# Attention values and softmax sums in separate PSUM banks: column halves of TensorE in place of values with a block of ones

### Which function is being tuned?

```python
s = concat([q @ k_ctx, where(mask, q @ k_band, -1e30), sink_logit])   # one softmax over all three
p = softmax(s)
out = p[ctx] @ v_ctx + p[band] @ v_band
```

### What does the change do?

The values of one key/value head are kept once: `vb` (8 blocks) and `cvb` (4 blocks), keys by 128 channels. Each tile's values matmuls become four with 64 output columns each: the values for head 0 to partitions 0 to 63 and for head 1 to partitions 64 to 127 of one bank, then the ones of `onesb` for head 0 and head 1 in the same way into the next bank. So group `("O", l, c, th, 0)` holds both heads' outputs and `("O", l, c, th, 1)` both heads' sums, each on the partitions where it is wanted. VectorE does one 128x512 copy and one 128x512 `tensor_scalar` in place of two of each on 64 partitions, and the copy comes first. The sink table has 4 columns, one per pair of heads, in place of 8. GpSimd's four memsets for the ones go, its four context transfers become one of the same rows at full width, and its eight copies become two.

```diff
-    vaug = abf(28672, [128, 4, 8, 128])
-    cvaug = abf(36864, [128, 4, 4, 128])
+    vb = abf(28672, [128, 8, 128])
+    cvb = abf(30720, [128, 4, 128])
...
     def pe_values(pe, l, gi):
...
+        pe.wait_ge(consts, "ones")
         if kind == "ctx":
-            pe.wait_ge(ones_ok, (l, "ctx", 1))
             pe.wait_ge(cv_in, l)
...
-            pe.wait_ge(vaug_ok, (l, 1))
+            pe.wait_ge(vb_ok, (l, 1))
...
-        for e_ in range(2):
-            group = ("O", l, c, th, e_)
+        vv = (cvb if kind == "ctx" else vb)[:, kb, g * 64:(g + 1) * 64]
+        for i, lhs in enumerate((vv, onesb[:, 0:64])):
+            group = ("O", l, c, th, i)
             if ti == 0:
-                pe_bank(pe, group, 4 + (2 * (c * 2 + th) + e_) % 3)
-            vv = cvaug[:, g * 2 + e_, kb, :] if kind == "ctx" else vaug[:, g * 2 + e_, kb, :]
-            ins = pe.matmul(PG(group)[:, q0:q1], vv, pt[gi % NPT][:, e_, 0:q1 - q0], start=(ti == 0), stop=(ti == ntl - 1))
-            ins.then_inc(pv_done, (l, gi, e_))
+                pe_bank(pe, group, 4 + (2 * (c * 2 + th) + i) % 3)
+            for e_ in range(2):
+                ins = pe.matmul(PG(group)[64 * e_:64 * e_ + 64, q0:q1], lhs, pt[gi % NPT][:, e_, 0:q1 - q0],
+                                start=(ti == 0), stop=(ti == ntl - 1))
+            ins.then_inc(pv_done, (l, gi, i))
...
-                for e_ in range(2):
-                    group = ("O", l, c, th, e_)
-                    own = slice(e_ * 64, e_ * 64 + 64)
-                    oth = slice(64 - e_ * 64, 128 - e_ * 64)
-                    ps = PG(group)
-                    dve.wait_ge(pv_done, (l, gi, e_))
-                    dve.tensor_scalar(rd[own, :], ps[oth, :], esink[own, l, 2 * c + e_:2 * c + e_ + 1], ALU.add).then_inc(rd_ok, (l, c, th, e_))
-                    dve.tensor_copy(ob[own, :], ps[own, :]).then_inc(by_dve, group)
-                dve.wait_ge(rd_ok, (l, c, th, 1))
-                dve.reciprocal(rd, rd).then_inc(rd_ok, (l, c, th, 2))
-                dve.wait_ge(rd_ok, (l, c, th, 2))
+                for i in range(2):
+                    group = ("O", l, c, th, i)
+                    dve.wait_ge(pv_done, (l, gi, i))
+                    if i == 0:
+                        dve.tensor_copy(ob, PG(group)).then_inc(by_dve, group)
+                    else:
+                        dve.tensor_scalar(rd, PG(group), esink[:, l, c:c + 1], ALU.add).then_inc(by_dve, group)
                 dve.wait_ge(by_dve, ("O", l, c, th, 1))
+                dve.reciprocal(rd, rd).then_inc(rd_ok, (l, c, th))
+                dve.wait_ge(rd_ok, (l, c, th))
+                dve.wait_ge(by_dve, ("O", l, c, th, 0))
                 dve.tensor_tensor(attnT[:, c, tsl(th)], ob, rd, ALU.mult).then_inc(attn_ok, (l, c, th))
...
-            for e_ in range(2):
-                pool.memset(cvaug[:, e_::2, :, 64 - 64 * e_:128 - 64 * e_], 1.0).then_inc(ones_ok, (l, "ctx", e_))
-            for e_ in range(2):
-                pool.memset(vaug[:, e_::2, :, 64 - 64 * e_:128 - 64 * e_], 1.0).then_inc(ones_ok, (l, "band", e_))
...
-            for g in range(2):
-                for e_ in range(2):
-                    pool.dma_start(cvaug[:, g * 2 + e_, :, e_ * 64:(e_ + 1) * 64],
-                                   cv_d[l][:, g * 64:(g + 1) * 64].rearrange("(k p) n -> p k n", p=128)).then_inc(cv_in, l)
+            pool.dma_start(cvb, cv_d[l].rearrange("(k p) n -> p k n", p=128)).then_inc(cv_in, l)
...
-                for g in range(2):
-                    for e_ in range(2):
-                        ins = pool.tensor_copy(vaug[:, g * 2 + e_, th * 4:(th + 1) * 4, e_ * 64:(e_ + 1) * 64],
-                                               vtok[:, th * 4:(th + 1) * 4, g * 64:(g + 1) * 64])
-                ins.then_inc(vaug_ok, (l, th))
+                pool.tensor_copy(vb[:, th * 4:(th + 1) * 4, :], vtok[:, th * 4:(th + 1) * 4, :]).then_inc(vb_ok, (l, th))
```

More of the change, by code:

```diff
@@ L33 @@
                ("cb", 4), ("clg", 4), ("clb", 4), ("bm", 24), ("l1g", 8), ("l1b", 8), ("fcw", 132),
-               ("fcb", 44), ("l2g", 8), ("l2b", 8), ("sink", 8)]:
+               ("fcb", 44), ("l2g", 8), ("l2b", 8), ("sink", 4)]:
     _VOFF[_n] = _o
@@ L268, in build_program @@
     lrudg = sb("lrudg", [128, 16, 128], BF16)
-    esink = sb("esink", [128, DEPTH, 8], F32)
+    esink = sb("esink", [128, DEPTH, 4], F32)
     fin = sb("fin", [128, 32], F32)
@@ L440, in build_program @@
     pads = sig("pads")
-    ones_ok = sig("ones_ok")
-    vaug_ok = sig("vaug_ok")
+    vb_ok = sig("vb_ok")
     rope_ok = sig("rope_ok")
@@ L970, in act_prepare @@
             act.activation(derl[:, l, 8:16], V(l, "llam", 0, 8), AF.Exp, scale=-1.0).then_inc(pre_act, (l, "exp"))
-            act.activation(esink[:, l, :], V(l, "sink", 0, 8), AF.Exp).then_inc(pre_act, (l, "sink"))
+            act.activation(esink[:, l, :], V(l, "sink", 0, 4), AF.Exp).then_inc(pre_act, (l, "sink"))
         for l in range(DEPTH):
@@ L1825, in _prep_shared @@
         put("l2b", _fm(f(inp["ln2_b"])[l]))
-        put("sink", np.broadcast_to(f(inp["attn_sink"])[l][None, :], (128, 8)))
+        put("sink", np.repeat(f(inp["attn_sink"])[l].reshape(4, 2).T, 64, axis=0))
     sh["vecs"] = vec
```

### What does the profiler show before the change?

One profiled execution on the slowest core, in us unless ns is written; L12 is line 12 of the kernel. 1 busy time (PEld: TensorE's weight loads), 2 busy tenths in 40 slices (PEclk: granted clock), 3 DMA queues, 4 the chain that ended last, 5 costly groups with the idle time before them and its releaser, 6 DMA issues.

```text
span 1338.2 us, 18890 instructions; the slowest of 8 cores (1330.7 to 1338.2 us)
## 1 busy us (share of the span) xinstructions
PE 1175.3 (88%) x6469; PEld 537.9 (40%) x6578; DVE 815.8 (61%) x1145; ACT 705.3 (53%) x852; POOL 212.3 (16%) x239
## 2 busy tenths in 40 slices
PE   3298869989997899999997887998999799999994
PEld 3143334434443344444443333443444334444443
DVE  2083665766655887771279575675654688786144
ACT  2317657766236665442363775775623666553253
POOL 1231010010000133340015001010000023333000
PEclk8598989999998899999999998998999899999997
DMA  9989941551783066557058982345096315543002
GB/s 209 157 119 221 164 76 36 106 113 30 153 183 75 1 104 113 95 92 119 2 109 103 243 130 53 75 95 114 2 209 137 63 27 111 108 84 65 1 12 115
DMA packets 66892, 134.59 MB, mean 101 GB/s; under 512 B 11568, under 2 KB 46832, under 8 KB 62960
## 3 DMA queue, kind: packets, MB, share of 16 engines
q0 software_dynamic: 45328, 95.10, 44.0%
q1 hardware_dynamic: 21472, 38.28, 9.9%
HBM read 204.40 MB, written 14.71 MB: 164 GB/s over the span
## 4 chain that ended last, share of the span: by engine, by line
PE 69%; DVE 12%; issue 7%; DMA 6%; ACT 6%; DVEq 0%; POOL 0%; ACTq 0%; POOLq 0%
PE ps L141 69%; ACT sb_arena L147 4%; DVE sb_xT L150 4%; DMA sb_wsl<-w_mod 3%; DVE sb_arena L150 3%; DMA sb_wsl<-w_in_ext 2%; DVE sb_arena L162 1%; ACT L147 1%; DVE sb_arena L168 1%; DVE sb_xT L156 1%; DVE sb_arena L156 1%; PE ps L144 1%; DMA sb_wsl<-wts 1%; DVE sb_arena L165 1%; DVE sb_arena L153 0%
## 5 line engine op out<-in xcount | busy, mean ns | idle before, releaser
L141 PE MATMUL ps<-sb_hT,sb_wsl 128*128 128x512 bf16 x2690 | 618.4, 384 | 33.8 <-DMA sb_wsl<-w_in_ext 14.1
L141 PEld LDWEIGHTS ps<-sb_hT,sb_wsl 128*128 128x128 bf16 x2752 | 270.7, 99 | 369.0 <-issue 56.8
L156 DVE SCALAR_TENSOR_TENSOR sb_arena<-ps,sb_vecs,sb_arena 128x1020 f32<-128x1020 f32 x176 | 220.1, 1273 | 48.1 <-ACT sb_arena L147 48.1
L147 ACT ACTIVATE sb_arena<-ps,sb_vecs 128x1024 f32<-128x1024 f32 x104 | 123.5, 1189 | 156.4 <-PE ps L141 72.3
L147 ACT ACTIVATE sb_arena<-sb_xT 128x512 bf16<-128x512 f32 x128 | 73.3, 621 | 132.0 <-DVE sb_xT L156 112.9
L141 PE MATMUL ps<-sb_arena 128*128 128x512 bf16 (+6 forms) x591 | 118.9, 337 | 24.5 <-ACT sb_arena L147 15.4
L147 ACT ACTIVATE sb_arena<-ps 128x512 f32<-128x512 f32 (+4 forms) x140 | 87.9, 647 | 76.0 <-PE ps L141 67.2
L147 ACT ACTIVATE sb_arena<-ps,sb_hbm 128x512 f32<-128x512 f32 x96 | 65.6, 688 | 116.9 <-PE ps L141 112.9
L156 DVE SCALAR_TENSOR_TENSOR sb_xT<-ps,sb_der,sb_xT 128x512 f32<-128x512 f32 x64 | 47.8, 749 | 128.2 <-PE ps L141 123.1
L174 POOL DMA_DIRECT2D sb_wsl<-wts x63 | 35.1, 557 | 513.0 <-PE ps L141 513.0
L150 DVE TENSOR_TENSOR sb_xT<-sb_xT,sb_arena 128x512 f32<-128x512 f32 x160 | 103.6, 686 | 20.4 <-ACT sb_arena L147 14.1
(11 more groups left out here) (112 smaller groups left out, 1250.2 us busy)
## 6 DMA issues: line engine op xcount, KB each, us to landing
sb_wsl<-wts POOLq DMA_DIRECT2D x30, 1024.0 KB, 9.4
sb_wsl<-w_mod POOLq DMA_DIRECT2D x24, 1024.0 KB, 17.1
sb_wsl<-wts POOLq DMA_DIRECT2D x24, 768.0 KB, 10.1
sb_upad<-sb_confT SPq DMA_DIRECT2D x128, 71.3 KB, 2.1
xk<-sb_xT SPq DMA_DIRECT2D x16, 512.0 KB, 19.2
sb_xT<-xk SPq DMA_DIRECT2D x16, 512.0 KB, 12.6
sb_arena<-wts POOLq DMA_DIRECT2D x8, 704.0 KB, 12.8
sb_wsl<-wts POOLq DMA_DIRECT2D x8, 704.0 KB, 7.8
```

The lines of the kernel that those rows point to most:

```text
L141: return Ins(self.e and self.e.matmul(out, lhsT, rhs, start=start, stop=stop))
L147: return Ins(self.e and self.e.activation(out=out, in_=in_, func=func, **kw))
L156: return Ins(self.e and self.e.scalar_tensor_tensor(out=out, in0=in0, scalar=scalar, in1=in1, op0=op0, op1=op1))
```

### How long did it take before?

| | |
|---|---|
| median of the runs | 1342.61 us (1341.64 to 1343.84) |
| profiled execution, own time | 1339.8 us |
| its span on the slowest core (core 2) | 1338.2 us; the eight cores 1330.7 to 1338.2 us |
| mean granted TensorE clock, core 2 | 0.952 |
| TensorE busy | 88% |
| VectorE, ScalarE, GpSimd busy | 61%, 53%, 16% |

### What was expected?

TensorE was taken to pace attention's groups, with VectorE's two last groups on the path once a layer. Ends -4.0 us plus loads +1.0 gave -3.0, so 1339.6 us on the median; range 1335 to 1347.5 us.

### Did it help?

About level: a run takes 0.27% less time than it did.

| | before | after |
|---|---|---|
| median of the runs | 1342.61 us | 1338.49 us (lowest 1337.3) |
| ratio of the runs, 95% interval | | 0.9973, 0.9964 to 0.9983 |
| profiled execution, slowest core's span | 1338.2 us (core 2) | 1337.0 us (core 6) |
| TensorE, VectorE busy, 108 to 184 us, the slowest core | 66.7, 45.3 us | 72.7, 37.3 us |

The change makes the kernel 0.27% faster, 3.6 us (0.0027 x 1342.6). The forecast was 3.0.

A forecast was written before the change was run, and what follows sets the result against it.

The forecast's parts named there:

- Halves side by side: Attention's values matmuls on TensorE: two 64-column halves run at once, a pair costing one slot, a tile two as before.
- VectorE's operations: VectorE in each attention group: one copy and one `tensor_scalar` fewer, 128 partitions as fast as 64; 7.22 us become 5.7.
- The bank waits, -0.41 a group: TensorE between attention groups: waits for VectorE's copy to free a bank vanish, seven a layer, -2.9 us.
- Changes of division, +0.34 a group in four steps: TensorE in steps ti 5 to 8: extra array-division switches ahead of values, 0.10 or 0.07 us each, +2.7 us a layer.
- The load of 64 columns, 0.015 us an entry: TensorE entering column halves: uncovered weight load at 72 exposed entries in two layers, +1.0 us in all.
- TensorE's end of attention, +0.7 us a layer with the loads: TensorE's finish of each layer's attention: bank waits and switches nearly cancel, put at +0.2 us before the loads.
- The end, -2.2 us a layer: Last group to gates: VectorE starts 0.5 us sooner and takes 1.5 less, so gates come 2.0 us sooner, TensorE's +0.2 included.
- GpSimd at 0: GpSimd's dropped memsets and transfer issues: nothing on the path waits for them; price 0, bounds -0.5 and +0.5 us.
- The rest of the kernel: Stretches outside attention and the work right behind it: the change was said to touch attention alone; no term in the sum.
- switches cost more: Rival: array switches in and out of halves cost 0.05 us more per change, +3.2 us in all, 1345.8 us; chance 0.16.
- Halves do not run side by side: Rival: the two halves of each values pair follow each other on TensorE, +40 us, 1382 us; chance 0.04.
- The two in between: Rivals: gains cancel more fully, about 1341.5 us, chance 0.30; slack hides more than three switches, 1335.5 us, chance 0.10.

The follow-up runs named there:

- runs 6: Changed kernel with masks also in two 64-column halves and modulation matmuls moved to context steps 1 and 3: 1330.04 us, ratio 0.9893 to the kernel before.
- run 8: Changed kernel with only the masks' additions in two 64-column halves, modulation left in place: 1343.45 us, median of three undisturbed runs; ratio on record 1.0001.
- Run 4: Changed kernel with VectorE's two operations in the other order, sums first, then the values' copy: 1346.64 us, ratio 1.0026 to the kernel before.
- Run 3: Changed kernel with two added 64x512 VectorE copies from the sums' bank ahead of the sink's addition: 1342.94 us, ratio 0.9988 to the kernel before.
- run 5: Changed kernel with GpSimd's earlier memsets, transfers and copies put back, surplus into unused places: 1338.17 us, ratio 0.9967 to the kernel before.
- run 9: Kernel before with only its modulation matmuls moved to context steps 1 and 3: 1343.61 us in one undisturbed run, ratio on record 1.0085.
- run 1: Kernel before with only each values matmul (values and ones) divided into two 64-column halves: 1349.52 us, ratio 1.0047.

### Why was the prediction right, and where its terms were off?

The forecast of -3.0 us stands beside -3.6 measured, and the mechanism is the forecast's: in the groups TensorE's lost bank wait and its added division changes nearly cancel, and VectorE's shorter chain counts once a layer, ahead of the gates. By its steps:

- **Halves side by side.** Right. The matmuls of a pair start 3 to 4 ns apart, and pairs of 512 columns 0.237 us apart behind a change of division (140.70 to 140.94); without a change ahead of them, in runs 6 and 8, 0.213.
- **VectorE's operations.** Right: 0.69 and 0.74 us at 128 partitions. The last group takes 5.60 us, 0.1 less than forecast, because the `tensor_scalar` starts 0.61 us after a copy of 0.69.
- **The bank waits, -0.41 a group.** Right. By the lengths of the steps the lost wait is 0.36 or 0.42 us by turns, and 0.73 in the one group with a wait of 0.80. Run 4 shows the term by its opposite, +0.43.
- **Changes of division, +0.34 a group in four steps.** Right: 2 x 0.093 behind masks and 2 x 0.068 behind modulation are 0.32. With the entries the four steps are 0.44 longer. The changes in the context steps stayed hidden (4.82 us before and after).
- **The load of 64 columns, 0.015 us an entry.** Too small: an entry costs 0.024 us (0.237 - 0.213; at 384, 256 and 128 columns it is 0.024 too), on the first pair after a change alone; by 72 entries that is 0.7 us more in all. The Trainium skill's rule ("TensorEngine Tiling (Array Packing)", Restrictions), that column tiling turns the fast weight load off, bears on it. The 27 ns that I had worked out from it are an estimate, and in size the measured 24 ns lie nearer to them than to my 15. The loads themselves do not last the columns / 1.2 ns of the Trainium skill ("TensorE: Matmul & The Clock Gate", LDWEIGHTS): in the trace those of 128x64 take 107 to 110 ns in the mean and not 53, those of 128x128 about 98, and the measurement decides. That the 24 ns come from the load is not shown.
- **TensorE's end of attention, +0.7 us a layer with the loads.** This is the step that was mis-sized: about +1.3 in layer 0 and +0.9 in layer 1 (the stages' -1.3 and -1.6 less the -2.6 and -2.5 of the end, below). Most of it is in the first group. I had priced it as any other, +0.4; from its reciprocal (-0.4 and -1.1, of which VectorE's chain is -1.55) TensorE came 1.1 and 0.5 later. It runs partly at the lower clock, in layer 0 for 3.4 us longer than before in three of the eight cores, and there the same matmuls take twice as long. By core 3, where the stretch is as long as before, about half of the 1.1 is due to it.
- **The end, -2.2 us a layer** from the start of TensorE's convolution to the gates (-0.2, -0.5 and -1.5). Too small, in the other direction: 10.26 us became 7.66 (185.34 to 193.00), -2.6; in layer 1, from TensorE's last values, 10.04 (813.07 to 823.11) became 7.52 (813.12 to 820.64), -2.5. VectorE starts its last group 0.07 us behind the convolution instead of 0.93; the group is 1.6 shorter, and the copy behind it comes 0.1 sooner. The wait ahead of the gates is 5.75 us, not the 6.4 of the forecast. Run 3 confirms that VectorE's saving counts here.
- **GpSimd at 0.** Right, by run 5.
- **The drops of the clock within the groups.** Not in the forecast. Stages with one went from 5 of 16 to none, worth 1.2 us in the mean over the cores (-4.1 against -2.9). That less idling of TensorE is the reason fits the windows above, and run 9, with the longest waits for a bank, has 10 such stages of 16; but no run isolates it, run 1 keeps the waits and has 2, and run 8 has 8 without any wait for a bank.
- **The rest of the kernel.** Put at nothing. In the profiled pair the stretch between the two attention stages took 2.1 us more, at a lower mean clock.

So two errors of 0.2 to 0.6 us a layer have opposite signs, and two things outside the sum, fewer drops of the clock in attention and more time at the lower clock behind it, are of the size of the result and opposite too. The signs and the places of the forecast's terms are borne out; that the total came within 0.6 us is in part luck. Of the rivals, "switches cost more" is refuted in its size: run 1 shows the cost alone, 0.53 us a group of which 0.44 is in the steps, where the forecast had 0.41 with the entries and this rival 0.45 more. "Halves do not run side by side" is refuted by the starts. The two in between differ from the forecast in amount only: by what the time tells (-3.6, interval -2.3 to -4.8) neither is excluded, but the parts agree with the forecast's, except for the first group and the end.

### What carries over to other kernels?

Before counting what a layout saves elsewhere, count its changes of the array's division per step, at about 0.1 us each (0.07 behind one-column matmuls); give neighbouring work (here the masks) the same division, and move work of another division to where TensorE waits anyway. Find for each stretch of a loop which engine times it: the same 16 modulation matmuls cost 0.36 us a group among the band tiles and 0.06 (0.36 - 0.30) among the context tiles. When one PSUM bank is wanted first by the next group, release that one first (here 7 us). Take a gain in one stage as an upper bound until the time of whole runs confirms it.

### What was not expected of the hardware?

- A copy from PSUM (0.69 us) and the `tensor_scalar` from PSUM behind it start 0.61 us apart; they overlap by 0.08 us.
- Two VectorE products of two SBUF inputs went from 1.28 to 3.53 us beside GpSimd's products, while operations that read PSUM kept their time.
- The granted clock falls to 0.50 in some cores' attention and not in others', with the same program; a stretch of 3.4 us of it costs 1.3 to 1.5 us. Small changes of the schedule took the number of such stages among 16 from 5 to 0 (the change), to 8 (masks alone) and to 10 (the modulation moved in the kernel before).
